# A 64-byte read of every 128th expert row, added to the queue of the weights

### What does this kernel compute?

```python
expert = e1 * PEER_N_KEYS + e2
g = jax.nn.softmax(sc, axis=-1)
...
u = w_down[ec]
a = jax.nn.gelu(jnp.einsum('cd,chkd->chk', xc, u), approximate=False)
vv = w_up[ec]
return jnp.einsum('chk,chkd->cd', gc * a, vv)
```

### Which lines change?

A tile `touched` of 128 x 16 floats is added. Before chunk 14, SyncE issues one transfer that reads the first 16 floats of rows 0, 128, 256, ... of the table, one row into each partition: 128 pieces of 64 bytes that lie 1 MB apart. Nothing reads the tile. SyncE waits for the transfer at the very end.

```diff
@@ build
         gbias = sb("gbias", [MH, 2])
+        touched = sb("touched", [128, 16])
         ones = sb("ones", [128, 128])
@@ blk.sync
             for n in range(3, len(CHUNKS)):
+                if CHUNKS[n] == ("wo", 1):
+                    sp.dma_start(touched[:], a["experts"].rearrange("(p r) d -> p r d", p=128)[:, 0, 0:16]).then_inc(S("touched"), 16)
                 if CHUNKS[n] == ("wq", 2):
...
             sp.dma_start(out[64:128], result[64:128]).then_inc(S("stored1"), 16)
+            sp.wait_ge(S("touched"), 16)
             sp.wait_ge(S("stored0"), 16)
```

### What did one profiled run look like?

The page is one execution under the profiler, slowest core; times in us unless marked ns, Lnnn a source line. Parts: engine busy times, 40 slices in busy tenths (PEclk is TensorE's granted clock), DMA queues, the critical chain, the costliest instruction groups (busy, mean ns, idle before and its releaser), DMA issues.

```text
span 237.4 us, 4528 instructions; the slowest of 8 cores (234.8 to 237.4 us)
## 1 busy us (share of the span) xinstructions
PE 151.8 (64%) x1866; PEld 105.4 (44%) x1866; DVE 146.4 (62%) x351; ACT 56.0 (24%) x108; POOL 79.1 (33%) x67
## 2 busy tenths in 40 slices
PE   0698999499999995978395500465333333333994
PEld 0198999499789885646374400111000000000231
DVE  1753999997589644333039498888555555554561
ACT  2671605429710331440002301211000000000010
POOL 2089222552800000000314760258644423870000
PEclk9999999889999998899887955555555555555799
DMA  6999999999999999999999999999999999999991
GB/s 185 311 338 306 342 322 342 341 351 331 340 341 338 327 344 326 333 342 322 348 329 302 312 298 341 335 351 334 345 338 341 342 340 333 333 337 338 312 304 39
DMA packets 11308, 76.17 MB, mean 321 GB/s; under 512 B 1360, under 2 KB 1648, under 8 KB 2456
## 3 DMA queue, kind: packets, MB, share of 16 engines
q1 hardware_dynamic: 6200, 42.32, 53.4%
q0 software_dynamic: 5088, 33.56, 42.3%
HBM read 75.74 MB, written 0.13 MB: 320 GB/s over the span
## 4 chain that ended last, share of the span: by engine, by line
PE 36%; DMA 28%; DVE 17%; issue 9%; POOL 4%; ACT 4%; POOLq 1%; SPq 0%; DVEq 0%; ACTq 0%
DMA ring<-in_experts,vm 24%; PE kv L883 10%; PE own L931 8%; PE kv L885 5%; DMA ring<-in_weights 4%; PE kv L931 3%; DVE wlo L483 3%; DVE mkbuf L565 3%; DVE ring L845 3%; POOL ring L354 2%; POOL ring L351 2%; PE kv L1117 2%; ACT whi L395 1%; PE kv L1097 1%; PE misc L977 1%
## 5 line engine op out<-in xcount | busy, mean ns | idle before, releaser
L1117 PE MATMUL kv<-ring,vm 128*32 128x256 f32 x256 | 33.7, 600 | 55.5 <-DVE vm L835 54.8
L845 DVE SCALAR_TENSOR_TENSOR ring<-ring,xT 128x1024 f32<-128x1024 f32 x32 | 39.1, 1223 | 22.2 <-DMA ring<-in_experts,vm 22.2
L351 POOL DMA_INDIRECT ring<-in_experts,vm x29 | 34.5, 1188 | 37.0 <-PE kv L1117 25.3
L1117 PEld LDWEIGHTS kv<-ring,vm 128*32 128x32 f32 x256 | 7.5, 136 | 82.3 <-issue 80.4
L301 POOL TENSOR_TENSOR wlo<-ring,whi 128x704 fp32r<-128x704 f32 x8 | 16.4, 2048 | 27.8 <-ACT whi L374 16.6
L471 ACT ACTIVATE vm<-vm 128x1 f32<-128x1 f32 x32 | 6.5, 203 | 74.6 <-DVE ring L845 74.6
L931 PE MATMUL own<-ring,hbuf 128*32 128x128 f32 x512 | 19.9, 319 | 6.4 <-issue 6.4
L931 PEld LDWEIGHTS own<-ring,hbuf 128*32 128x32 f32 x512 | 17.7, 130 | 7.8 <-issue 7.4
L483 DVE TENSOR_TENSOR wlo<-ring,whi 128x1344 fp32r<-128x1344 f32 x8 | 17.4, 2170 | 4.2 <-ACT whi L374 3.5
L337 POOL TENSOR_TENSOR xT<-hbuf,rb 128x256 f32<-128x256 f32 x4 | 2.8, 726 | 51.3 <-DVEq L740 51.3
L835 DVE TENSOR_SCALAR vm<-pack,vm 128x32 f32<-128x32 f32 x32 | 13.2, 414 | 8.7 <-ACT vm L471 8.7
(11 more groups left out here) (227 smaller groups left out, 251.8 us busy)
## 6 DMA issues: line engine op xcount, KB each, us to landing
ring<-in_weights SPq DMA_DIRECT2D x38, 1024.0 KB, 20.7
xT<-in_xT SPq DMA_DIRECT2D x1, 1024.0 KB, 6.0
mkbuf<-in_keysT SPq DMA_DIRECT2D x1, 1024.0 KB, 22.3
ring<-in_experts,vm POOLq DMA_INDIRECT x38, 26.0
out<-nat SPq DMA_DIRECT2D x2, 64.0 KB, 2.0
pack<-in_pack SPq DMA_DIRECT2D x1, 127.0 KB, 2.3
angles<-in_angles SPq DMA_DIRECT2D x2, 32.0 KB, 20.9
smask<-in_smask SPq DMA_DIRECT2D x1, 32.0 KB, 20.4
```

The source lines that it names most:

```text
L351: P.indirect_dma_start(gring[:, slot, :], None, a["experts"], bass.IndirectOffsetOnAxis(ap=expert[:, grp, k:k + 1], axis=0)).then_inc(S("r ...
L845: V.scalar_tensor_tensor(out=down, in0=down, scalar=1.0, in1=xrep, op0=ALU.mult, op1=ALU.mult, accum_out=dots[:, i:i + 1]).then_inc(S("dot ...
L1117: last = mm(acc[OWN * j:OWN * j + OWN, :], spread[:, i % SPREADS, :], gring[:, slot, at:at + COLS], start=False, stop=i == GATHERS - 1)
```

### What were the times without the change?

| | before |
|---|---|
| time, median of 3 (lowest to highest) | 239.25 us (238.78 to 239.76) |
| the profiled execution's own time | 239.25 us |
| its span on the slowest core (core 3) | 237.4 us |
| span of the 8 cores | 234.8 to 237.4 us |
| busy: TensorE, VectorE, ScalarE, GpSimd | 151.8, 146.4, 56.0, 79.1 us |
| moved by DMA on core 3 | 76.17 MB, 321 GB/s |
| queue of the weights (q1) | 42.32 MB in 6200 packets |
| queue of the gathers (q0) | 33.56 MB in 5088 packets |
| issue to landing, median | weights 20.7 us, gathers 26.0 us |

### Did it help?

Slower: a run takes 0.72% more time than it did.

The kernel with the change takes 241.28 us (240.15 to 242.97, 17 runs) against 239.54 us (238.25 to 242.3, 17 runs) for the kernel before on the same chips: a ratio of 1.0072, interval 1.0055 to 1.0089. It is slower by 1.7 us, 0.7%.

What follows compares the result with a forecast made beforehand. It took the DMA engines to bound the kernel: 239.25 us plus 0.4 us for the touch, minus 0.5 to 0.7 us for quicker first gathers, about 239.0 us, range 237.6 to 240.2 us.

Steps and rivals of the forecast that it cites:

- the DMA engines bound the kernel: Whole kernel: DMA share 0.94 to 1.00 between 125 and 200 us, so whatever occupies the DMA engines moves the end.
- The price of the transfer: Weights' queue: 128 added packets of 64 bytes at 54 ns each, on 16 engines, cost 0.4 us.
- The credit of 0.5 us for the first gathers: Gathers from 127 us: touching the table first heals a third of a 1.5 us rate dip, giving back 0.5 us.
- The further 0.2 us: In the final sum: the gain subtracted was written as 0.5 to 0.7 us, though only 0.5 us was credited.
- The prediction's case for a loss: Small transfer: scattered packets cost 0.34 us each, 2.7 us with nothing back, ending at 241.9 us; slower by over 0.5%: 0.14.

### Why was the prediction wrong?

The prediction put the time at 239.0 us, range 237.6 to 240.2 us, most likely unchanged with a lean to the gain. It came out at 241.28 us, slower by 0.72% (0.55% to 0.89%).

**The main cause.** The 128 small reads lie exactly 1 MB apart, and while they are served the DMA rate of all 8 cores collapses, although weights are queued behind them: from 94 to 100 us a core moves 214 GB/s in the mean, 319 before, and core 5 as little as 42 GB/s in one microsecond. This is called the hole below. With the step cut from 128 rows to 127 and nothing else changed, the rate there is 309 GB/s and the time 240.23 us, ratio 1.0013 (0.9986 to 1.0040), where the change has 1.0072 (1.0055 to 1.0089). So it is shown that the exact step of 1 MB makes both the hole and the lost time. That some part of the memory or of the way to it takes such reads one after the other is only argued.

The Trainium skill, in DMA: Bandwidth & Descriptors, section "Latency and other measured facts", reports for copies of 16 KiB a partition that the rate falls as the distance between the rows of two partitions grows through powers of two (207 GB/s at 512 KiB, 164 at 2 MiB, 103 at 4 MiB) and is full again, 214, when the 4 MiB are padded by 4 KiB; it names channels of the memory that alias as the reason, as an inference. This case's traces agree with the pattern, for far smaller reads: a step of 1 MB makes the hole, one that is 8 KB shorter does not (309 GB/s), nor does one of 128 KB (313).

**That the DMA engines bound the kernel, so that what holds them up moves the end: right.** The DMA share is 0.94 to 1.00 in nearly all windows before, so the lost transfer time could not be hidden completely, and it came out at the end.

**The price of the transfer, 54 ns a packet, 0.4 us in all: the step that failed.** The figure came from the 160 packets of the weights' queue behind 160 us. These belong to the stores of the result:

```profile
out<-nat SPq DMA_DIRECT2D x2, 64.0 KB, 2.0
```

They are 128 writes of 1 KB and 32 packets of 4 bytes, not reads of 64 bytes with a step of 1 MB. As an estimate from the rates, the hole alone is 0.63 MB a core, at 338 GB/s 1.9 us of all 16 engines, so 1.9 x 16 / 128 = 0.24 us a packet, over four times as much. For small reads that do not lie 1 MB apart 0.4 us, a ratio of 1.0017, agrees with what was measured: neighbouring rows gave 1.0033 (1.0007 to 1.0059), 127-row steps 1.0013 (0.9986 to 1.0040) and rows of the weights 128 KB apart 0.9994 (0.9969 to 1.0018). What the sum had at nothing is the address pattern. Nor does busy time show it: in the hole the busy share falls to 0.11, so a price per packet read from busy time misses the waiting between packets.

**The credit of 0.5 us for the first gathers: failed too.** The idea was that the rate dips when the first gathers meet a cold table, and that a touch ahead of them heals a third of that. The dip is still there: 326 GB/s before and 319 after in the mean of the cores from 136 to 150 us, and 325 with the step of 127 rows, where no hole disturbs it. The further 0.2 us in the prediction's "0.5 to 0.7" had no working. And 128 first contacts with a step of 127 rows made no hole, so first contact as such showed no price to be saved.

**The prediction's case for a loss: the right direction, the wrong reason, and too little chance.** It said 2.7 us if a scattered packet cost as much as an average one (0.34 us), so 241.9 us; measured is 1.7 us. The prediction gave slower only 0.14. It held that scattered packets might be dear, but packets scattered with another step are cheap; that its 241.9 us lies near the 241.28 us measured is luck.

**Where the 1.9 us of the hole went.** They were not simply added. Behind the hole, from 100 to 106 us, the cores run at 399 GB/s for 6 us, above the 338 of the long run, and get 0.42 of the 0.63 MB back. But the weights of the query matrix come later: the first product with the keys starts at 123.4 us in place of 121.1 (mean of the cores), and the first gather is issued at 128.8 in place of 126.4. By then few weights are left in the queue, and from 128 to 134 us the rate is 292 GB/s in place of 333, which loses 0.24 MB again. As an estimate, 0.63 - 0.42 + 0.24 = 0.45 MB at 338 GB/s is 1.3 us, near the 1.2 us by which the mean span of the 8 cores grew (236.4 to 237.6 us); the time of the slowest core grew by 1.7 us. The order of these events is read from the traces; that the second hole follows from the first one was not tried by itself. With the step of 127 rows the first gather is issued at 126.9 us and the rate from 128 to 134 us is 335 GB/s.

**What stays open.** Issued twice in a row the transfer cost no more than once (ratio 1.0055, 1.0031 to 1.0079), and with a copy some 50 us ahead the later one makes only a third of the hole, in one profile each, with the same rows read early or their neighbours. So a repetition is milder, if not free, and why is not shown. Against an effect of first contact, a weaker pattern of 32 places 1 MB apart, 4 rows at each, made the same hole in the weights (252 GB/s from 94 to 97 us, 323 before), where 28 of the places had been read, and in the unread table (257). Those two runs were not clearly slower: ratios 1.0020 (0.9991 to 1.0048) and 1.0021 (0.9999 to 1.0043). Whether the collision is in the memory or in how addresses are looked up is not settled, and no other power of two as a step, between 128 KB and 1 MB or above, was tried.

### What carries over to other kernels?

Before adding even a tiny transfer, write down the distances between its rows: here 128 pieces exactly 1 MB apart nearly stopped a core's queue for microseconds (42 GB/s in one of them), and one row of 8 KB less in the step avoided it. A transfer whose data nobody uses still costs time when it stands in a queue whose engines are the bound. A price per packet holds for the size, direction and distances of the packets it was read from. A gain argued from a dip in the rate needs the dip to be tied to its cause first; this one stayed as it was.

### What did the hardware show that I had not expected?

In the hole the DMA engines are counted as idle (share 0.11 on core 5) although a full queue stands behind; a low share does not mean that there was nothing to do. After it, the 8 cores move 399 GB/s in the mean for 6 us (each at least 382), where the long run gives 338 at a share of 0.99, so a share near 1.00 is not the engines' highest rate. The Trainium skill, in HBM Reference, section "Specifications (TRN2)", gives about 358 GB/s as a core's share when both cores of a pair stream; the 338 of the long run is near it, while the 399 of these 6 us lies above it.
